# Norm factors of a hybrid decoder step as exp(-0.5 ln(mean + eps)) on ScalarE, instead of a root on ScalarE and a reciprocal on VectorE

## The chip, the cores and the metric

One core of a Trainium2 chip runs the whole program. The metric is the device time of that core in microseconds (us); lower is better. PE is TensorE, DVE is VectorE, ACT is ScalarE, POOL is GpSimd, SP is the engine that issues most of the transfers.

## The reference

One inference step of a one-layer decoder on 1024 prompt tokens and 8 sample tokens, 1032 columns in all, width 1024. All of it is float32. What matters here is where a norm stands:

```python
def rmsnorm(x, g):
    xf = x.astype(jnp.float32)
    y = xf * lax.rsqrt(jnp.mean(xf * xf, axis=-1, keepdims=True) + EPS)
    return (y * g.astype(jnp.float32)).astype(x.dtype)

h = rmsnorm(x, g_mix); z = h @ w_in            # q, k, v, two recurrent, three short-conv parts
merged = concatenate([rmsnorm(a_out, ...), rmsnorm(b_out, ...), rmsnorm(c_out, ...)])
x = x + merged @ w_out
up = rmsnorm(x, g_ffn) @ w_up
x = x + (silu(gate) * u) @ w_down              # after a causal conv over tokens
y = rmsnorm(x, g_final)
```

A is windowed attention (8 heads, softmax with exp), B a gated linear recurrence (sigmoid, tanh, exp, root, gelu), C a short gated convolution.

## The kernel before

Activations lie with features on the 128 partitions and tokens along the free dimension. The 1032 tokens are three tiles (t = 0, 1, 2) of TW = 344 columns. Weights come in 512 KB slots of 128x1024; ACT rounds each to a high part (`hi`, L550), DVE forms the remainder (`w_lo_ffn`, L869), and every product is three matmuls (high x high, high x low, low x high). A "job" is one block of 128 output features for one tile: 24 matmuls over eight chunks of the contraction.

The stages, in order of time in the profile: input projection (to about 137 us), attention with the remaining projection jobs filled in between (to about 258 us), output projection (24 jobs, o = 0 to 23, to about 353 us), feed-forward, in a loop for most of it (to about 1083 us), and the final stage, in which the last 24 down-projection groups, the final norm and the output interleave. Each engine runs its own hand-written queue, in program order; semaphores tie them. Nothing is reordered by a scheduler.

A norm goes like this. ACT squares the tile (`square`, L553, or `sq_x`, L581 and L585), DVE adds the squares over the chunks (`sq_tree`, L858 and L859), PE multiplies by a matrix of ones so that each partition has the column's sum (`task`, L1629), ACT takes sqrt(sum/width + eps) from PSUM (`root`, L558) and counts `read_a`, DVE inverts it in place (`reciprocal`, L863). There are 15 of these: x (input), B, A, C and X (ahead of the feed-forward), three tiles each. DVE's users of the factor come behind it in its own queue: `evac` (L891) multiplies PSUM by it, `a_scale`, `b_scale` and `c_scale` (L1138, L1131, L1179) scale the branches. PE waits on `read_a` only to reuse the PSUM bank of the sum.

At the end the same is written out again for the three tiles of the final norm: `fin_square` (L809), `fin_add` (L1443) and the sum on PE (L1798), `fin_root` (L820) on ACT, `fin_reciprocal` (L1432) on DVE, then `fin_scale` on DVE (L1447) or a multiplication on POOL (L521), and the output transfers. `fin_root(0)` and `fin_root(1)` stand in ACT's queue behind the third square of the following tile, `fin_root(2)` at its end. `fin_reciprocal(0)` and `(1)` stand in DVE's queue behind the fifth evacuation of the following tile.

The queues around three places matter in the prediction.

- Start. ACT: `root` of x tile 0, squares of tiles 1 and 2 (L585), `hi(3)`, `root` of tiles 1 and 2. DVE: reciprocal 0, evacuation of job 0, `sq_tree` of tile 1, `w_lo_ffn(2)` (which PE's job 6 needs), `sq_tree` of tile 2, and so on.
- Output projection. ACT at o = 3 and 4: `root` C1, `hi` of slot 23, square of C2; at o = 5 and 6: `merged_c(1)` (L680), `root` A2, `hi` of slot 25. DVE at o = 4: `w_lo_ffn` 23, `out_evac`, `sq_tree` C2, `ab_lo`, reciprocal C1, `c_scale(1)`; at o = 6: `w_lo_ffn` 25, `out_evac` (L1210), `c_lo(1)` (L1188). PE's job o = 8, the first of tile 1, needs `c_lo(1)` at its seventh chunk:

```python
if m == 0 and k == 6:
    pe.wait_ge(h_ready, X_SPLITS + 2 * t + 2)
```

- End. ACT: last square, `fin_root(2)`. DVE: two `fin_scale` of tile 1, `fin_reciprocal(2)`, eight `fin_scale`.

ScalarE evaluates its functions from a table. The program writes no loads of tables; they are put in by the toolchain ahead of an activation whose function needs another table, and show as ACT_TABLE_LOAD under that activation's line. L564 (start) and L830 (before the final stage) are one-column activations written only so that the table of the next roots is loaded early.

Of the kernel before, what the change touches and what calls it, by code (L numbers as in the profile page):

```python
# [29 lines left out]
P = 128  # L30
D = 1024
# [4 lines left out]
NT = 3  # L36
# [176 lines left out]
def build(nc, dram, outs):  # L213
    ctx = ExitStack()
    with ctx:
# [147 lines left out]
        task_done, read_a, read_v = sem("task_done"), sem("read_a"), sem("read_v")  # L363
# [14 lines left out]
        fin_sq_ready, fin_added, fin_sum_done, fin_root_done = sem("fin_sq_ready"), sem("fin_added"), sem("fin_sum_done"), sem("fin_root_done")  # L378
# [148 lines left out]
        def _(act):  # L527
# [36 lines left out]
            nc.scalar.activation(small[:, 63:64], eps[:, 0:1], ACT.Sqrt)  # L564
# [18 lines left out]
            root(("norm", "x", 0), rstd[:, tile(0)], D)  # L583
# [3 lines left out]
            root(("norm", "x", 1), rstd[:, tile(1)], D)  # L587
            root(("norm", "x", 2), rstd[:, tile(2)], D)
# [46 lines left out]
            for t in range(NT):  # L635
                root(("norm", "B", t), rstd_b[:, tile(t)], 2 * P)
# [61 lines left out]
            for i in range(UNITS):  # L698
                if i >= 2:
                    probs_t_copy(i - 2)  # L700
                if i == 8:
                    square_a(0)
                if i == 10:
                    act.wait_ge(kv_stored, 16 * 2)
                    root(("norm", "A", 0), rstd_a[0], HG * P)
                if i == 13:
                    square_c(0)
                    merged_ab(0)
                if i == 14:
                    root(("norm", "C", 0), rstd_c[0], 2 * P)  # L710
# [15 lines left out]
            root(("norm", "A", 1), rstd_a[1], HG * P)  # L726
            probs_t_copy(UNITS - 1)
            hi(OUT_SLOT0 + 3)
            for o in range(NT * KD):
                if o:  # L730
                    hi(OUT_SLOT0 + o + 3)
                if o == 2:
                    square_c(1)
                    merged_ab(1)
                if o == 4:
                    square_c(2)
                if o == 3:
                    square_a(2)
                    root(("norm", "C", 1), rstd_c[1], 2 * P)
                if o == 5:  # L740
                    merged_c(1)
                    root(("norm", "A", 2), rstd_a[2], HG * P)
                if o == 8:
                    root(("norm", "C", 2), rstd_c[2], 2 * P)
                if o == 9:
                    merged_ab(2)
                if o == 11:
                    merged_c(2)
                if o in X2_AT:
                    x2_hi(*X2_AT[o])  # L750
                if o == 18:
                    root(("norm", "X", 0), rstd[:, tile(0)], D)
            root(("norm", "X", 1), rstd[:, tile(1)], D)
            x2_hi(2, 0, KD)
            root(("norm", "X", 2), rstd[:, tile(2)], D)
# [74 lines left out]
            nc.scalar.activation(small[:, 62:63], eps[:, 0:1], ACT.Sqrt)  # L830
# [7 lines left out]
            for t in range(NT):  # L838
                for m in range(KD):
                    fin_square(t, m)  # L840
                    if t and m == 2:
                        fin_root(t - 1)
                    if t < NT - 2 or t == NT - 2 and m < FIN_POOL:
                        fin_gain(t, m)
            fin_root(NT - 1)
# [3 lines left out]
        def _(dve):  # L849
# [60 lines left out]
            reciprocal(("norm", "x", 0), rstd[:, tile(0)])  # L910
# [7 lines left out]
            reciprocal(("norm", "x", 1), rstd[:, tile(1)])  # L918
            evac(2, k_sb)
            evac(3, x_pad[:, 3:])  # L920
            reciprocal(("norm", "x", 2), rstd[:, tile(2)])
# [168 lines left out]
            for j in range(len(FIRST_JOBS), FILL_JOB0):  # L1090
                s, t = z_job(j)
                if 28 <= j < 30:
                    reciprocal(("norm", "B", j - 28), rstd_b[:, tile(j - 28)])
# [119 lines left out]
            for i in range(UNITS):  # L1213
# [3 lines left out]
                if i == 0:  # L1217
                    reciprocal(("norm", "B", NT - 1), rstd_b[:, tile(NT - 1)])
# [8 lines left out]
                if i == 10:  # L1227
                    reciprocal(("norm", "A", 0), rstd_a[0])
                    a_scale(0)
# [8 lines left out]
                if i == 14:  # L1238
                    reciprocal(("norm", "C", 0), rstd_c[0])
                    dve.wait_ge(w_lo_ready, OUT_SLOT0)  # L1240
                    w_lo_ffn(OUT_SLOT0)
# [14 lines left out]
            for o in range(NT * KD):  # L1256
# [9 lines left out]
                if o == 0:  # L1266
                    reciprocal(("norm", "A", 1), rstd_a[1])
                    w_lo_ffn(OUT_SLOT0 + 3)
# [8 lines left out]
                if o == 4:  # L1277
                    reciprocal(("norm", "C", 1), rstd_c[1])
                    c_scale(1)
                if o == 6:  # L1280
                    c_lo(1)
                if o == 7:
                    reciprocal(("norm", "A", 2), rstd_a[2])
                if o == 8:
                    a_scale(2)
                if o == 9:
                    reciprocal(("norm", "C", 2), rstd_c[2])
# [8 lines left out]
                if o == 20:  # L1296
                    reciprocal(("norm", "X", 0), rstd[:, tile(0)])
# [55 lines left out]
            reciprocal(("norm", "X", 1), rstd[:, tile(1)])  # L1353
            carry_in(0, pad_g)
            carry_in(1, pad_u)
            for f in range(len(FIRST_JOBS)):
                s, t = FIRST_JOBS[f]
                if f == 4:
                    reciprocal(("norm", "X", 2), rstd[:, tile(2)])
# [152 lines left out]
            for t in range(NT):  # L1512
                for m in range(KD):
# [3 lines left out]
                    if t and m == 4:  # L1517
                        fin_reciprocal(t - 1)
# [3 lines left out]
            fin_reciprocal(NT - 1)  # L1522
# [6 lines left out]
        def _(pe):  # L1529
# [255 lines left out]
            def fin_sum(n):  # L1785
# [10 lines left out]
                if t and ms[0] == 0:  # L1796
                    pe.wait_ge(fin_root_done, t)
# [112 lines left out]
```

## Time and profile before

| | |
|---|---|
| median of 3 runs | 1124.78 us (1124.31 to 1125.24) |
| profiled execution, its own time | 1124.28 us |
| its span, first to last instruction | 1122.5 us |
| PE busy | 1099.5 us, 98% |
| DVE busy | 795.8 us, 71% |
| ACT busy | 332.8 us, 30% |
| mean granted TensorE clock | 0.996 |

The profile is one execution. Between its span and its own time lie 1.78 us that no engine's record covers. "Idle before <-X" in a row means that the engine had nothing to do until X released it.

### The profile page before, as it was taken

The numbers are of one execution on the slowest core, as the hardware profiler recorded it, in microseconds if no ns is written. First come the engines' busy times: TensorE is split into PE (matmuls) and PEld (weight loads), VectorE is DVE, ScalarE is ACT, GpSimd is POOL, SyncE is SP. The second block draws the span as 40 slices with busy tenths as digits, with TensorE's granted clock in tenths as the row PEclk, the third lists the DMA queues.
The fourth block names the chain that finished last, engine by engine and source line by source line (L and its number), as shares of the span: only waits on it lengthen the run. The fifth ranks groups of instructions, "written<-read, shape, count | busy, mean of one in ns | idle before, by whom it ended". The sixth has DMA issues, their size and how long they took to land.

```text
span 1122.5 us, 18120 instructions
## 1 busy us (share of the span) xinstructions
PE 1099.5 (98%) x6996; PEld 1069.2 (95%) x6996; DVE 795.8 (71%) x1524; ACT 332.8 (30%) x538; POOL 18.8 (2%) x30
## 2 busy tenths in 40 slices
PE   7999999999999999999999999999999999999995
PEld 6999988888999999999999999999999999999994
DVE  6963788998977866757666667565666667576778
ACT  7443445576456211111111111111111111111243
POOL 0000000000000000000000000000000000000004
PEclk9999999999999999999999999999999999999998
DMA  6311210125442111111111111111111111111104
GB/s 250 103 38 34 94 39 20 38 77 201 140 147 79 39 57 39 40 54 47 47 37 56 50 44 37 56 37 56 37 56 37 56 37 42 52 53 42 38 16 151
DMA packets 25178, 72.17 MB, mean 64 GB/s; under 512 B 3472, under 2 KB 10000, under 8 KB 25104
## 3 DMA queue, kind: packets, MB, share of 16 engines
q1 hardware_dynamic: 24992, 71.45, 18.5%
q8 instruction: 28, 0.46, 0.2%
q10 hardware_dynamic: 144, 0.15, 0.1%
q14 instruction: 14, 0.11, 0.0%
HBM read 66.76 MB, written 5.87 MB: 65 GB/s over the span
## 4 chain that ended last, share of the span: by engine, by line
PE 90%; DVE 6%; ACT 1%; issue 1%; DMA 1%; SPq 0%; DVEq 0%; ACTq 0%
PE psum L1538 70%; PE psum L1745 7%; PE psum L1575 2%; PE psum L1604 2%; PE psum L1606 2%; PE psum L1605 2%; PE psum L1691 1%; PE psum L1641 1%; PE psum L1681 1%; DMA x_sb<-in_x 1%; PE psum L1629 1%; PE psum L1591 1%; DVE zb L1432 0%; DVE att L1443 0%; DVE zb L975 0%
## 5 line engine op out<-in xcount | busy, mean ns | idle before, releaser
L1538 PE MATMUL psum<-h_hi,w_hi 128*128 128x344 f32 x1176 | 379.2, 322 | 0.5 <-DVE zb L1308 0.5
L1538 PE MATMUL psum<-h_lo,w_hi 128*128 128x344 f32 x1176 | 376.2, 320 | 0.0
L1538 PE MATMUL psum<-h_hi,w_lo 128*128 128x344 f32 x1176 | 376.1, 320 | 0.0
L550 ACT ACTIVATE w_hi<-raw 128x1024 fp32r<-128x1024 f32 x88 | 93.1, 1058 | 447.6 <-PE psum L1538 424.2
L1538 PEld LDWEIGHTS psum<-h_hi,w_hi 128*128 128x128 f32 x1176 | 221.2, 188 | 1.9 <-issue 0.8
L1538 PEld LDWEIGHTS psum<-h_lo,w_hi 128*128 128x128 f32 x1176 | 221.1, 188 | 0.9
L1538 PEld LDWEIGHTS psum<-h_hi,w_lo 128*128 128x128 f32 x1176 | 221.4, 188 | 0.0
L1349 DVE TENSOR_TENSOR x_sb<-psum,x_sb 128x344 f32<-128x344 f32 x240 | 121.6, 515 | 79.6 <-PE psum L1538 79.5
L1538 PE MATMUL psum<-act_hi,w_hi 128*128 128x344 f32 x480 | 153.9, 321 | 1.0 <-DVE x_sb L1349 1.0
L1538 PE MATMUL psum<-act_hi,w_lo 128*128 128x344 f32 x480 | 154.5, 322 | 0.0
L1538 PE MATMUL psum<-act_lo,w_hi 128*128 128x344 f32 x480 | 153.7, 320 | 0.0
L869 DVE TENSOR_TENSOR w_lo<-raw,w_hi 128x1024 fp32r<-128x1024 f32 x87 | 106.1, 1219 | 8.8 <-ACT w_hi L550 8.7
L1310 DVE TENSOR_TENSOR zb<-psum,zb 128x336 f32<-128x336 f32 x44 | 22.4, 508 | 114.2 <-PE psum L1538 111.3
L1538 PEld LDWEIGHTS psum<-act_hi,w_hi 128*128 128x128 f32 x480 | 90.3, 188 | 1.3 <-DVE x_sb L1349 1.3
L1538 PEld LDWEIGHTS psum<-act_lo,w_hi 128*128 128x128 f32 x480 | 90.4, 188 | 0.0
L1538 PEld LDWEIGHTS psum<-act_hi,w_lo 128*128 128x128 f32 x480 | 90.2, 188 | 0.0
L1308 DVE TENSOR_TENSOR zb<-psum,zb 128x344 f32<-128x344 f32 x88 | 44.7, 511 | 28.3 <-PE psum L1538 27.2
L975 DVE SCALAR_TENSOR_TENSOR zb<-zb,const 128x1048 f32<-128x1048 f32 x43 | 56.3, 1310 | 5.5 <-DVE zb L974 0.2
L977 DVE SCALAR_TENSOR_TENSOR zb<-zb,const 128x1024 f32<-128x1024 f32 x43 | 55.3, 1285 | 5.5 <-DVE zb L975 0.2
L766 ACT ACTIVATE act_hi<-zb 128x1032 fp32r<-128x1032 f32 x20 | 21.4, 1068 | 96.3 <-DVE zb L1338 92.2
L759 ACT ACTIVATE zb<-zb 128x1048 f32<-128x1048 f32 x22 | 23.8, 1081 | 79.1 <-DVE zb L979 79.1
L642 ACT ACTIVATE att<-att,small 128x256 f32<-128x256 f32 (+1 forms) x64 | 30.9, 484 | 42.3 <-DVE small L1033 42.3
(240 smaller groups left out, 1560.7 us busy)
## 6 DMA issues: line engine op xcount, KB each, us to landing
raw<-in_w SPq DMA_DIRECT2D x106, 512.0 KB, 3.2
x_sb<-in_x SPq DMA_DIRECT2D x8, 516.0 KB, 4.9
out_y<-x_sb SPq DMA_DIRECT2D x12, 344.0 KB, 2.5
x_sb<-in_x SPq DMA_DIRECT2D x2, 1376.0 KB, 11.4
x_sb<-in_x SPq DMA_DIRECT2D x4, 344.0 KB, 5.4
zb<-in_ck SPq DMA_DIRECT2D x1, 512.0 KB, 3.6
zb<-in_cv SPq DMA_DIRECT2D x1, 512.0 KB, 4.5
out_k_old<-in_k_keep SPq DMA_DIRECT2D x1, 508.0 KB, 5.8
```

What stands on the lines that cost most here:

```text
L550: nc.scalar.activation(split_hi[split_of(s)][:, :], raw[s % RAW][:, :], ACT.Copy).then_inc(w_hi_ready, 1)
L642: nc.scalar.activation(probs[b][:, c, low:], probs[b][:, c, low:], ACT.Exp, bias=neg_max[b][:, c:c + 1], accum_out=sums[b][:, c:c + 1])
L759: nc.scalar.activation(y_g, y_g, ACT.Silu).then_inc(silu_done, 1)
L869: V.tensor_tensor(split_lo[split_of(s)][:, :], raw[s % RAW][:, :], f32(split_hi[split_of(s)][:, :]), ALU.subtract).then_inc(w_lo_ready, 1)
L975: link(V.scalar_tensor_tensor(out=tmp, in0=pad[:, 1:1 + YC], scalar=w(1), in1=tmp, op0=ALU.mult, op1=ALU.add))
L977: V.scalar_tensor_tensor(out=out[:, 0:SEQ], in0=pad[:, 2:2 + SEQ], scalar=w(2), in1=tmp[:, 0:SEQ], op0=ALU.mult, op1=ALU.add)
L1308: V.tensor_tensor(pad[:, 2 + t * TW:2 + (t + 1) * TW], src, scale, ALU.mult).then_inc(job_read, 1)
L1349: V.tensor_tensor(x_sb[:, m, tile(t)], down_ps[d % 4], x_sb[:, m, tile(t)], ALU.add).then_inc(down_read, 1)
L1538: ins = mm(out, a, b, start=(at == 0), stop=(at == n - 1))
L1575: ins = mm(first_ps[f], a, b[:, k, tile(t)], start=(at == 0), stop=(at == 3 * KD - 1))
L1604: mm(out, wh, h_hi[:, k, tile(t)], start=(k == 0), stop=False)
L1745: ins = mm(out, a, b, start=(at == 0), stop=(at == 3 * KD - 1))
```

## The change

Every `root` becomes a `factor`: ACT takes the logarithm of the same expression into the same place, counts `read_a` as before, waits for itself, and takes exp(-0.5 v) in place, which counts a new semaphore. DVE's reciprocal is gone; a wait on that semaphore stands where it was. In the final norm `fin_reciprocal` and its two places in DVE's queue are gone altogether, and the second activation of ACT counts `fin_rstd_ready`. The two one-column activations ask for Ln where they asked for Sqrt. The recurrence keeps its own Sqrt.

```diff
-            def root(name, dst, width):
+            def factor(name, dst, width):
                 act.wait_ge(task_done, done_at(name))
-                nc.scalar.activation(dst, (side_ps if name in SIDE else task_ps)[:, 0:TW], ACT.Sqrt, bias=eps[:, 0:1],
+                nc.scalar.activation(dst, (side_ps if name in SIDE else task_ps)[:, 0:TW], ACT.Ln, bias=eps[:, 0:1],
                                      scale=1.0 / width).then_inc(read_a, 1)
+                act.wait_ge(read_a, read_at(name))
+                nc.scalar.activation(dst, dst, ACT.Exp, scale=-0.5).then_inc(rstd_ready, 1)
...
-            nc.scalar.activation(small[:, 63:64], eps[:, 0:1], ACT.Sqrt)
+            nc.scalar.activation(small[:, 63:64], eps[:, 0:1], ACT.Ln)
...
-            def fin_root(t):
+            def fin_factor(t):
                 act.wait_ge(fin_sum_done, sum(u <= t for u, _ in FIN_GROUPS))
-                nc.scalar.activation(rstd[:, tile(t)], task_ps[:, 0:TW], ACT.Sqrt, bias=eps[:, 0:1],
-                                     scale=1.0 / D).then_inc(fin_root_done, 1)
+                nc.scalar.activation(rstd[:, tile(t)], task_ps[:, 0:TW], ACT.Ln, bias=eps[:, 0:1],
+                                     scale=1.0 / D).then_inc(fin_log_done, 1)
+                act.wait_ge(fin_log_done, t + 1)
+                nc.scalar.activation(rstd[:, tile(t)], rstd[:, tile(t)], ACT.Exp, scale=-0.5).then_inc(fin_rstd_ready, 1)
...
-            nc.scalar.activation(small[:, 62:63], eps[:, 0:1], ACT.Sqrt)
+            nc.scalar.activation(small[:, 62:63], eps[:, 0:1], ACT.Ln)
...
-            def reciprocal(name, dst):
-                dve.wait_ge(read_a, read_at(name))
-                link(V.reciprocal(dst, dst))
+            def factor_wait(name):
+                dve.wait_ge(rstd_ready, read_at(name))
...
-            def fin_reciprocal(t):
-                dve.wait_ge(fin_root_done, t + 1)
-                V.reciprocal(rstd[:, tile(t)], rstd[:, tile(t)]).then_inc(fin_rstd_ready, 1)
...
-                    if t and m == 4:
-                        fin_reciprocal(t - 1)
...
-            fin_reciprocal(NT - 1)
             dve.wait_ge(fin_rstd_ready, NT)
```

All calls of `root` and `reciprocal` are renamed in place; PE's wait on `fin_root_done` is one on `fin_log_done`.

## Rows read from the trace of the kernel before

**Rows 1.** Part 1 of the page: busy us, share, instructions.
```profile
PE 1099.5 (98%) x6996; PEld 1069.2 (95%) x6996; DVE 795.8 (71%) x1524; ACT 332.8 (30%) x538; POOL 18.8 (2%) x30
```

**Rows 2.** ACT's groups by line and shape: busy us, mean ns, idle before.
```profile
L809 ACT ACTIVATE att<-x_sb 128x344 f32<-128x344 f32 x7 | 3.4, 487 | 2.0 <-DVE x_sb L1427 2.0
...
L558 ACT ACT_TABLE_LOAD x4 | 5.1, 1283 | 0.1
```

**Rows 3.** ACT's timeline (start, us, instruction), exp and ln of the decay constants.
```profile
39.38 1.28 ACT L591 ACT_TABLE_LOAD   x1
...
40.89 1.28 ACT L592 ACT_TABLE_LOAD   x1
```

**Rows 4.** ACT's timeline around two roots, in attention (A0) and after (A1).
```profile
210.48 1.28 ACT L558 ACT_TABLE_LOAD   x1
...
212.34 1.28 ACT L642 ACT_TABLE_LOAD   x1
213.63 0.51 ACT L642 ACTIVATE att<-att,small 128x256 f32<-128x256 f32 x1
...
258.00 1.28 ACT L558 ACT_TABLE_LOAD   x1
261.56 0.55 ACT L558 ACTIVATE zb<-psum,eps 128x344 f32<-128x344 f32 x1 [2.27 <-PE psum L1629]
```

**Rows 5.** ACT's timeline at the start, squares of tiles 1 and 2.
```profile
25.63 0.55 ACT L558 ACTIVATE zb<-psum,eps 128x344 f32<-128x344 f32 x1 [0.73 <-PE psum L1629]
26.07 4.89 ACT L585 ACTIVATE zb<-x_sb 128x2752 f32<-128x2752 f32 x2
```

**Rows 6.** DVE's timeline at the start: reciprocal, first tree, remainder of slot 2.
```profile
27.07 2.29 DVE L863 RECIPROCAL zb<-zb 128x344 f32<-128x344 f32 x1
...
29.83 2.49 DVE L858 TENSOR_TENSOR zb<-zb 128x1376 f32<-128x1376 f32 x2
...
32.79 1.31 DVE L869 TENSOR_TENSOR act_lo<-raw,act_hi 128x1024 fp32r<-128x1024 f32 x1
```

**Rows 7.** PE's timeline at the start of job 6.
```profile
34.16 0.42 PE L1538 MATMUL psum<-h_hi,act_hi 128*128 128x344 f32 x1 [0.32 <-DVE act_lo L869]
```

**Rows 8.** ACT's timeline in the output projection: C1 and slot 23, A2 and slot 25.
```profile
278.01 1.05 ACT L550 ACTIVATE act_hi<-raw 128x1024 fp32r<-128x1024 f32 x1
...
288.13 0.53 ACT L558 ACTIVATE zb<-psum,eps 128x344 f32<-128x344 f32 x1
288.56 1.05 ACT L550 ACTIVATE w_hi<-raw 128x1024 fp32r<-128x1024 f32 x1
```

**Rows 9.** DVE's timeline there: remainder 23, c_scale(1), remainder 25, c_lo(1).
```profile
280.65 1.22 DVE L869 TENSOR_TENSOR act_lo<-raw,act_hi 128x1024 fp32r<-128x1024 f32 x1
...
286.25 1.06 DVE L1179 SCALAR_TENSOR_TENSOR zb<-zb,const 128x344 f32<-128x344 f32 x2
...
289.64 1.23 DVE L869 TENSOR_TENSOR w_lo<-raw,w_hi 128x1024 fp32r<-128x1024 f32 x1 [0.76 <-ACT w_hi L550]
...
291.21 0.94 DVE L1188 TENSOR_TENSOR h_lo<-zb,h_hi 128x344 fp32r<-128x344 f32 x2
```

**Rows 10.** PE's timeline at the first matmul of job o = 8.
```profile
291.03 0.32 PE L1745 MATMUL psum<-h_hi,w_hi 128*128 128x344 f32 x1
```

**Rows 11.** ACT's timeline at the end: root of tile 1, last square, last root.
```profile
1104.06 0.53 ACT L820 ACTIVATE zb<-psum,eps 128x344 f32<-128x344 f32 x1
...
1110.64 0.49 ACT L809 ACTIVATE att<-x_sb 128x344 f32<-128x344 f32 x1 [0.58 <-DVE x_sb L1427]
1112.54 0.55 ACT L820 ACTIVATE zb<-psum,eps 128x344 f32<-128x344 f32 x1 [1.42 <-PE psum L1798]
```

**Rows 12.** DVE's timeline at the end: the last two reciprocals, the last eight scalings.
```profile
1106.47 2.29 DVE L1432 RECIPROCAL zb<-zb 128x344 f32<-128x344 f32 x1
...
1113.12 2.30 DVE L1432 RECIPROCAL zb<-zb 128x344 f32<-128x344 f32 x1
1115.46 3.99 DVE L1447 SCALAR_TENSOR_TENSOR x_sb<-x_sb,const,zb 128x344 f32<-128x344 f32 x8
```

More of the change, by code:

```diff
@@ L582, in _ @@
                     hi(2)
-            root(("norm", "x", 0), rstd[:, tile(0)], D)
+            factor(("norm", "x", 0), rstd[:, tile(0)], D)
             for t in range(1, NT):
@@ L586, in _ @@
             hi(3)
-            root(("norm", "x", 1), rstd[:, tile(1)], D)
-            root(("norm", "x", 2), rstd[:, tile(2)], D)
+            factor(("norm", "x", 1), rstd[:, tile(1)], D)
+            factor(("norm", "x", 2), rstd[:, tile(2)], D)
             act.wait_ge(lam_ready, 1)
@@ L635, in _ @@
             for t in range(NT):
-                root(("norm", "B", t), rstd_b[:, tile(t)], 2 * P)
+                factor(("norm", "B", t), rstd_b[:, tile(t)], 2 * P)
             def exps(u):
@@ L704, in _ @@
                     act.wait_ge(kv_stored, 16 * 2)
-                    root(("norm", "A", 0), rstd_a[0], HG * P)
+                    factor(("norm", "A", 0), rstd_a[0], HG * P)
                 if i == 13:
@@ L709, in _ @@
                 if i == 14:
-                    root(("norm", "C", 0), rstd_c[0], 2 * P)
+                    factor(("norm", "C", 0), rstd_c[0], 2 * P)
                 if i == 15:
@@ L725, in _ @@
             hi(OUT_SLOT0 + 2)
-            root(("norm", "A", 1), rstd_a[1], HG * P)
+            factor(("norm", "A", 1), rstd_a[1], HG * P)
             probs_t_copy(UNITS - 1)
@@ L738, in _ @@
                     square_a(2)
-                    root(("norm", "C", 1), rstd_c[1], 2 * P)
+                    factor(("norm", "C", 1), rstd_c[1], 2 * P)
                 if o == 5:
                     merged_c(1)
-                    root(("norm", "A", 2), rstd_a[2], HG * P)
+                    factor(("norm", "A", 2), rstd_a[2], HG * P)
                 if o == 8:
-                    root(("norm", "C", 2), rstd_c[2], 2 * P)
+                    factor(("norm", "C", 2), rstd_c[2], 2 * P)
                 if o == 9:
@@ L751, in _ @@
                 if o == 18:
-                    root(("norm", "X", 0), rstd[:, tile(0)], D)
-            root(("norm", "X", 1), rstd[:, tile(1)], D)
+                    factor(("norm", "X", 0), rstd[:, tile(0)], D)
+            factor(("norm", "X", 1), rstd[:, tile(1)], D)
             x2_hi(2, 0, KD)
-            root(("norm", "X", 2), rstd[:, tile(2)], D)
+            factor(("norm", "X", 2), rstd[:, tile(2)], D)
             def silu(n, i=None):
@@ L909, in _ @@
             x_split(2, range(KD))
-            reciprocal(("norm", "x", 0), rstd[:, tile(0)])
+            factor_wait(("norm", "x", 0))
             evac(0, k_sb)
@@ L917, in _ @@
             evac(1, x_pad[:, 3:])
-            reciprocal(("norm", "x", 1), rstd[:, tile(1)])
+            factor_wait(("norm", "x", 1))
             evac(2, k_sb)
             evac(3, x_pad[:, 3:])
-            reciprocal(("norm", "x", 2), rstd[:, tile(2)])
+            factor_wait(("norm", "x", 2))
             evac(4, k_sb)
@@ L1092, in _ @@
                 if 28 <= j < 30:
-                    reciprocal(("norm", "B", j - 28), rstd_b[:, tile(j - 28)])
+                    factor_wait(("norm", "B", j - 28))
                 if s in LX_SLOTS:
@@ L1217, in _ @@
                 if i == 0:
-                    reciprocal(("norm", "B", NT - 1), rstd_b[:, tile(NT - 1)])
+                    factor_wait(("norm", "B", NT - 1))
                 if i == 2:
@@ L1227, in _ @@
                 if i == 10:
-                    reciprocal(("norm", "A", 0), rstd_a[0])
+                    factor_wait(("norm", "A", 0))
                     a_scale(0)
@@ L1238, in _ @@
                 if i == 14:
-                    reciprocal(("norm", "C", 0), rstd_c[0])
+                    factor_wait(("norm", "C", 0))
                     dve.wait_ge(w_lo_ready, OUT_SLOT0)
@@ L1266, in _ @@
                 if o == 0:
-                    reciprocal(("norm", "A", 1), rstd_a[1])
+                    factor_wait(("norm", "A", 1))
                     w_lo_ffn(OUT_SLOT0 + 3)
@@ L1277, in _ @@
                 if o == 4:
-                    reciprocal(("norm", "C", 1), rstd_c[1])
+                    factor_wait(("norm", "C", 1))
                     c_scale(1)
@@ L1282, in _ @@
                 if o == 7:
-                    reciprocal(("norm", "A", 2), rstd_a[2])
+                    factor_wait(("norm", "A", 2))
                 if o == 8:
@@ L1286, in _ @@
                 if o == 9:
-                    reciprocal(("norm", "C", 2), rstd_c[2])
+                    factor_wait(("norm", "C", 2))
                 if o == 10:
@@ L1296, in _ @@
                 if o == 20:
-                    reciprocal(("norm", "X", 0), rstd[:, tile(0)])
+                    factor_wait(("norm", "X", 0))
             V.memset(pad_g[:, 0:2], 0.0)
@@ L1352, in _ @@
             w_lo_ffn(FFN_SLOT0 + 2)
-            reciprocal(("norm", "X", 1), rstd[:, tile(1)])
+            factor_wait(("norm", "X", 1))
             carry_in(0, pad_g)
@@ L1358, in _ @@
                 if f == 4:
-                    reciprocal(("norm", "X", 2), rstd[:, tile(2)])
+                    factor_wait(("norm", "X", 2))
                 ffn_evac(FFN_JOB0 + f, t, (pad_g, pad_u)[s], None, first_ps[f])
```

10 lines of the change are left out of this document (5 added, 5 removed).

## The prediction, made before the changed kernel was run

> **What bounds the kernel now.** I read the page's first part, then PE's waits, then the timelines of the three engines around every norm. PE is busy for 1099.5 of 1122.5 us, DVE for 71% and ACT for 30% [rows 1]. So neither the 18 reciprocals of DVE nor the spare time of ACT is worth anything by itself. Time moves only where a factor, or something queued behind it, is what PE next waits for, and after PE's last matmul, where the end is a chain of ACT, DVE and the last transfers. The reader should take three such places from the rows. At the start PE's job 6 is released by DVE [rows 7]. In the output projection job o = 8 needs a product of DVE with little to spare [rows 9, 10]. At the end the last root, the last reciprocal and eight scalings stand in a line with nothing beside them [rows 11, 12]. The feed-forward loop, from about 390 to 1045 us, has no norm in it and is untouched.
>
> **What goes and what comes.** A reciprocal of 128x344 takes 2.30 us [rows 12] (2.29 at the start [rows 6]). Eighteen of them go, 41 us of DVE. Ln replaces the root with the same operands, 0.55 us [rows 4], and I cost that at nothing: same shape, same source, same bias; a different price would have to come from the function, between -0.1 and +0.1 us by the spread of ACT's rows on this shape. The added Exp is SBUF to SBUF, 128x344, with immediate operands, as the square of L809 in that form: 0.49 us [rows 2]. Eighteen make 8.8 us of ACT.
>
> **The table loads** decide the rest. Each takes 1.283 us [rows 2]. Where two activations with different tables follow each other, a load stands between them: Exp, then Ln, in the decay constants, have one each [rows 3]. With a look ahead, one table for both would have saved the second load; there is none, so the table is picked for the function at hand, and the one picked for Exp does not hold Ln. Whether the one picked for Ln holds Exp, no row shows, because what follows that Ln is a sigmoid. Both bounds, then. If it holds Exp, a factor needs no load between its halves, and the factor is ready 0.49 us after the logarithm. If it does not, 1.28 + 0.49 = 1.77 us after it, and the next Ln needs a load again. I take the second, because in rows 3 the two functions are already fetched by separate loads; the first remains a rival.
>
> The Trainium skill ("ScalarE: Activation LUTs", Table sets: the hidden batching unit) says that ln followed by exp is one load, since one set holds both. Its page "ScalarE activation tables: per-element evaluation and per-set limits" (Table sets in the compiler and the runtime) says that loads are placed by the greedy longest run. By that, the pair in rows 3 should have had one load; it has two, so for this program the trace speaks against the second rule and leaves the first open. By the pages the sum would be that of the first rival below.
>
> With two tables I count the loads along ACT's queue: 20 become 46. ACT grows by 26 x 1.28 + 8.8 = 42 us to about 375 us, still a third of the span. Not all of it is late. In attention (A0, C0) a root already has a load on either side, because exps follow [rows 4]; the Exp only takes the place of the second load's user, and 0.49 us is all that comes. And a load is issued ahead of its activation's wait: at A1 it ran at 258.00 while the sum came at 261.56 [rows 4]. So the load ahead of Ln is hidden wherever ACT is early, and the one between Ln and Exp never is.
>
> **Start.** Root 0 ran at 25.63, the squares of tiles 1 and 2 from 26.07 [rows 5]. With the load and Exp the squares begin 1.8 us later, at 27.9, and the first of the two ends at 27.9 + 2.45 = 30.3. DVE, without its reciprocal, would be free earlier (factor at 27.95, evacuation until 28.5), but its tree of tile 1 must wait for that square: 30.35 for 29.83 [rows 6]. Everything behind shifts by 0.5: the remainder of slot 2 from 32.79 to 33.3 [rows 6], and PE's job 6, which it releases, from 34.16 to 34.65 [rows 7]. Cost **0.5 us**, and PE has no later idle time in which to win it back. Bounds 0.3 and 0.8. The roots of tiles 1 and 2 are each later by 3.05 us of ACT, but their users on DVE lose a reciprocal apiece, so no evacuation comes after PE wants its bank.
>
> **Recurrence and attention.** The B factors come ready 2 us before the evacuations that share the queue, and exps wait for DVE anyway. A0 and C0 move the exps by at most 0.49 us, with several us to PE's transposes; DVE gets each factor earlier than with its reciprocal. Cost 0. If the cover were gone, 0.5 us each.
>
> **Output projection.** Here A1, C1, A2, C2 and X0 had no load between them and now have two each, 2 x 1.28 + 0.49 = 3.05 us in ACT's queue per factor. Behind C1 stands slot 23: its high part moves from 278.01 [rows 8] to 281.05, and DVE's remainder, which waits for it 1.05 us later, from 280.65 [rows 9] to 282.15. From there to c_scale(1) it was 5.60 us with the reciprocal [rows 9] and is 3.27 without, so c_scale(1) starts at 285.4, which is 0.85 us early. merged_c(1) and A2 follow: Ln at 288.13 - 0.85, and behind it slot 25 at 288.56 [rows 8] - 0.85 + 3.05 = 290.8. The remainder of slot 25 waited for exactly that and goes from 289.64 to 291.85, and c_lo(1) behind it ends not at 292.15 but at 294.4 [rows 9]. PE starts job 8 at 291.03 [rows 10] and reaches the seventh chunk 18 matmuls of 0.157 us later, at 293.85. It now waits about **0.5 us**. Bounds: 0, if DVE is freed by a little more than I reckon, and 1.35, if the 0.85 us of earliness is not there. A1, C2, X0, X1 and X2 I followed in the same way; the shifted high parts still arrive more than 1 us ahead of PE's need. Cost 0.
>
> **End.** ACT's queue is nearly full in tile 1 of the final norm, and factor 0 adds 1.77 us to it, in place of 2.29 us of DVE two groups later: even. Factor 1 adds 3.05 us behind 1104.06 [rows 11], so it ends at 1107.65; the next square and the addition of it end at 1108.65, and DVE's next evacuation then starts where the reciprocal until 1108.76 [rows 12] had let it. Even again. The last square ends at 1111.13 and the sum comes at 1112.54 [rows 11]: the load ahead of Ln, 1.28 us, just fits. From the end of the root to the first scaling it was 2.34 us [rows 12] and 0.03 to start; now load, Exp and two gaps are 1.83. Gain **0.5 us**. Bounds: a loss of 0.8, if that load isn't hidden, and a gain of 0.6.
>
> **Sum** against the profiled execution (1124.28 us, of which 1122.5 are the span): +0.5 + 0.5 - 0.5 = +0.5, so 1124.8. The median of the runs is 0.5 above the profiled execution, which makes 1125.3.
>
> **Rivals.** *One table for both (Ln's table holds Exp).* For: nothing in rows 3 excludes it. Against: rows 3 show separate picks. Then loads fall from 20 to 12. Start: the squares are 0.5 late, but the tree of tile 1 starts at 29.0 and PE's idle 0.32 us [rows 7] goes, -0.3. Output projection 0. End: DVE is no longer held by reciprocal 1 until 1108.76, which lets the last evacuations, squares and sums come earlier by between 0 and 2.29 us, I take 1.0 because PE's last groups are themselves only just done; and the last factor is ready 0.5 after Ln, not 2.3: -1.8. Together -3.1, so 1121.2 in the profile, **1121.7** as a median.
>
> *ScalarE's queue holds PE (slower).* The same place as above, and the point from which it decides is c_lo(1) ending after about 295.6, a stall of 1.75 us. It comes if DVE's earliness is eaten by waits for ACT (square of C2 behind slot 23) and if the pair of C2 pushes slots 27 and 28 as well: 1.35 + about 1.0 there, 0.5 at the start, and the last load unhidden, +0.8: +3.65, **1128.4**.
>
> *A load costs more than its row.* If a load after an activation also had a gap g, it would cost g at the start, 4 g at job 8 (two factors) and g at the end, and already g = 0.3 us would make the change slower by over 0.2%. Rows 4 speak against it: load at 212.34, next activation at 213.63. The Trainium skill ("ScalarE: Activation LUTs", What ACT_TABLE_LOAD costs) has a drain of about 1380 ns with each load; with it the sum would be about +8.8 us, 1134.
>
> **Chances.** Two tables as worked out 0.58, one table 0.25, ACT's queue holds PE 0.13, costlier loads 0.02, something else 0.02. The likeliest has its own range of 1123.8 to 1127.0. About 0.2%, 2.2 us, can be told from no change; faster by more is the one-table case and a little of the first, 0.27; slower by more is the two slow ones and a tail, 0.16; within it 0.57. The range takes in the one-table case below and goes to 1127.3 above.
>
> **What would show it.** Right: 46 loads on ACT; Exp of 0.49 us, 1.28 us behind each Ln; job 6 at about 34.6; an idle of PE near 293.9 released by c_lo; the last scalings starting 1.8 us after Ln's end; DVE busy about 755 us. Wrong: 12 loads, or a PE wait in the output projection over 2 us, or gaps behind loads.

## The result, and the profile after

The changed kernel takes 1126.3 us (median of 20 runs, 1126.0 to 1127.4), the kernel before 1124.68 us in the same series (20 runs). The ratio is 1.0014, with a 95% interval of 1.0008 to 1.002: a loss of 1.6 us, less than the 0.2% that the chances take as the bound. 1125.3 was predicted, so the forecast "within 0.2%" came out, 1.0 us too low. The profiled execution took 1126.79 us, of which 1125.0 are the span; before, 1124.28 and 1122.5. All executions but one ran at a mean granted clock of 0.994 or more; the one, of the experiment with the final norm on one table, had 0.558 and took 1811.2 us, and it stands in no interval here.

Part 1 of the page of the changed kernel, in the columns of [rows 1]:

```profile
PE 1101.1 (98%) x6996; PEld 1070.2 (95%) x6996; DVE 757.0 (67%) x1506; ACT 374.7 (33%) x582; POOL 18.5 (2%) x30
```

ACT has 41.9 us more and DVE 38.8 us less. Of 582 instructions on ACT, 46 are table loads, where [rows 2] belonged to a kernel with 20. ACT's loads that stand under the lines of a factor (L558 is Ln and L561 Exp of the fifteen norms, L822 and L825 those of the final norm), with busy us, mean ns and idle before:

```profile
L561 ACT ACT_TABLE_LOAD x15 | 19.2, 1283 | 0.3
L558 ACT ACT_TABLE_LOAD x14 | 18.0, 1283 | 0.2
...
L825 ACT ACT_TABLE_LOAD x3 | 3.8, 1283 | 0.1
L822 ACT ACT_TABLE_LOAD x2 | 2.6, 1283 | 0.0
```

Every Exp of the eighteen has a load of its own, and so has every Ln but two: the first and the one of final tile 0, whose tables the one-column activations had loaded. So Ln and Exp come from two tables here, as the likeliest case had it.

Where the 2.51 us between the two profiled executions arise is best read from points that both programs have. The points are PE's first matmul, one matmul near 258 us (end of attention), one near 1063 us (late in the feed-forward), the start of the last root or Ln, the first of the eight last scalings, and the end of the span. The third column is the kernel with one table, whose run is the first experiment.

| stretch, us | before | after | one table |
|---|---|---|---|
| start to PE's first matmul | 7.45 | 7.81 | 7.64 |
| to the matmul near 258 | 250.68 | 251.57 | 250.27 |
| to the matmul near 1063 | 805.25 | 806.48 | 805.37 |
| to the last root or Ln | 49.16 | 49.89 | 47.63 |
| to the first of the last scalings | 2.92 | 2.38 | 1.10 |
| to the end of the span | 7.04 | 6.87 | 6.89 |
| outside the span | 1.78 | 1.79 | 1.74 |
| sum | 1124.28 | 1126.79 | 1120.64 |

The first row depends on when the input lands and differs from run to run whatever the change (8.14 in one of the experiments). The rest says: +0.9 at the start, +1.2 in the middle, +0.7 and -0.5 in the final stage. The two profiled executions lie further apart (2.51 us) than the medians (1.6 us): the one before is 0.4 below its median, the one after 0.5 above.

The timelines of the three engines at the three places follow (start, us, instruction, idle before), in each fence first the start, then the output projection, then the end. ACT's, against [rows 5, 8, 11]:

```profile
26.23 0.55 ACT L558 ACTIVATE zb<-psum,eps 128x344 f32<-128x344 f32 x1 [0.97 <-PE psum L1626]
26.80 1.28 ACT L561 ACT_TABLE_LOAD   x1
28.09 0.49 ACT L561 ACTIVATE zb<-zb 128x344 f32<-128x344 f32 x1
28.49 4.88 ACT L587 ACTIVATE zb<-x_sb 128x2752 f32<-128x2752 f32 x2
...
277.80 1.34 ACT L553 ACTIVATE att<-zb 128x1376 f32<-128x1376 f32 x1
...
282.71 1.05 ACT L550 ACTIVATE act_hi<-raw 128x1024 fp32r<-128x1024 f32 x1
...
288.15 0.87 ACT L682 ACTIVATE h_hi<-zb 128x344 fp32r<-128x344 f32 x2 [2.78 <-DVE zb L1183]
...
292.59 1.04 ACT L550 ACTIVATE w_hi<-raw 128x1024 fp32r<-128x1024 f32 x1
...
1108.16 0.55 ACT L822 ACTIVATE zb<-psum,eps 128x344 f32<-128x344 f32 x1
1108.73 1.28 ACT L825 ACT_TABLE_LOAD   x1
1110.03 0.49 ACT L825 ACTIVATE zb<-zb 128x344 f32<-128x344 f32 x1
1110.42 0.44 ACT L811 ACTIVATE psum<-x_sb 128x344 f32<-128x344 f32 x1
...
1114.35 1.28 ACT L822 ACT_TABLE_LOAD   x1
1115.75 0.55 ACT L822 ACTIVATE zb<-psum,eps 128x344 f32<-128x344 f32 x1
```

DVE's, against [rows 6, 9, 12]:

```profile
31.01 2.50 DVE L862 TENSOR_TENSOR zb<-zb 128x1376 f32<-128x1376 f32 x2 [1.88 <-ACT zb L587]
...
283.79 1.23 DVE L873 TENSOR_TENSOR act_lo<-raw,act_hi 128x1024 fp32r<-128x1024 f32 x1 [1.60 <-ACT act_hi L550]
...
287.06 1.06 DVE L1183 SCALAR_TENSOR_TENSOR zb<-zb,const 128x344 f32<-128x344 f32 x2
...
293.67 1.23 DVE L873 TENSOR_TENSOR w_lo<-raw,w_hi 128x1024 fp32r<-128x1024 f32 x1 [3.99 <-ACT w_hi L550]
...
295.24 0.93 DVE L1192 TENSOR_TENSOR h_lo<-zb,h_hi 128x344 fp32r<-128x344 f32 x2
...
1110.90 0.52 DVE L1443 TENSOR_TENSOR att<-psum,att 128x344 f32<-128x344 f32 x1 [2.09 <-ACT psum L811]
...
1118.13 3.99 DVE L1447 SCALAR_TENSOR_TENSOR x_sb<-x_sb,const,zb 128x344 f32<-128x344 f32 x8 [1.55 <-ACT zb L825]
```

PE's, against [rows 7, 10]:

```profile
34.21 0.82 PE L1626 MATMUL psum<-zb,ones 128*128 128x344 f32 x2 [0.47 <-DVE zb L863]
...
35.37 0.43 PE L1535 MATMUL psum<-h_hi,act_hi 128*128 128x344 f32 x1 [0.35 <-DVE act_lo L873]
...
295.15 0.32 PE L1742 MATMUL psum<-h_hi,w_lo 128*128 128x344 f32 x1
296.23 0.43 PE L1742 MATMUL psum<-h_hi,w_hi 128*128 128x344 f32 x1 [0.75 <-DVE h_lo L1192]
296.49 0.32 PE L1742 MATMUL psum<-h_lo,w_hi 128*128 128x344 f32 x1
...
1101.18 0.85 PE L1795 MATMUL psum<-att,ones 128*128 128x344 f32 x2 [0.45 <-DVE att L1443]
...
1109.82 0.32 PE L1535 MATMUL psum<-h_hi,w_lo 128*128 128x344 f32 x1
1111.47 0.85 PE L1795 MATMUL psum<-att,ones 128*128 128x344 f32 x2 [1.33 <-DVE att L1443]
1111.89 0.58 PE L1535 MATMUL psum<-h_hi,w_hi 128*128 128x344 f32 x1
...
1114.29 1.42 PE L1795 MATMUL psum<-att,ones 128*128 128x344 f32 x4 [1.03 <-DVE att L1443]
```

**Start.** The Exp begins 0.01 us behind its load: no gap. DVE now waits 1.88 us for the square of tile 1 where it had a reciprocal to do, and PE waits twice, for the tree (0.47) and for the remainder (0.35), where it waited once. Job 6 begins 35.37 - 7.81 = 27.56 us after PE's first matmul. It was 34.16 [rows 7] - 7.45 = 26.71: +0.85.

**Output projection.** Slot 25 comes late on ACT (292.59), its remainder late on DVE after 3.99 us idle, and job o = 8 stops until the second `c_lo(1)` is done (295.24 + 0.93 = 296.17). The records give PE 0.75 us of idle time there. The cost is more: behind the matmul at 295.15 the next two would have come at 295.31 and 295.47, since matmuls start every 0.157 us there. The second of them came at 296.49. That is 1.02 us.

**End.** The load at 1114.35 fits ahead of the last Ln, and from that Ln to the first scaling it is 1118.13 - 1115.75 = 2.38 us for 2.92: the gain of 0.54 is real. But PE waits 1.33 us at 1111.47 for the addition of a square (1110.90 on DVE, 1110.42 on ACT) that stands behind factor 1, and its last group, from 1111.89 on, stands behind that. The last group of the kernel before (its last matmul at 1108.68) stood behind no such wait:

```profile
1102.84 0.85 PE L1798 MATMUL psum<-att,ones 128*128 128x344 f32 x2 [0.20 <-DVE att L1443]
...
1107.31 0.74 PE L1798 MATMUL psum<-att,ones 128*128 128x344 f32 x2
...
1108.68 0.32 PE L1538 MATMUL psum<-h_hi,w_lo 128*128 128x344 f32 x1
...
1111.08 1.43 PE L1798 MATMUL psum<-att,ones 128*128 128x344 f32 x4 [2.08 <-DVE att L1443]
```

### The profile page after: what moved, and what is told of

It reads as the page before. It is cut to its first block, busy times and chain, and to the rows that moved or that the text cites. A ratio compares the mean times of both kernels' runs of the same rounds, so it can differ in the third digit from the quotient of the medians.

```text
span 1125.0 us, 18146 instructions
## 1 busy us (share of the span) xinstructions
PE 1101.1 (98%) x6996; PEld 1070.2 (95%) x6996; DVE 757.0 (67%) x1506; ACT 374.7 (33%) x582; POOL 18.5 (2%) x30
## 4 chain that ended last, share of the span: by engine, by line
PE 89%; DVE 5%; ACT 3%; issue 2%; DMA 1%; SPq 0%; DVEq 0%; ACTq 0%
PE psum L1535 69%; PE psum L1742 5%; PE psum L1572 4%; PE psum L1601 2%; PE psum L1602 2%; PE psum L1603 2%; PE psum L1678 1%; PE psum L1688 1%; PE psum L1638 1%; DMA raw<-in_w 1%; PE psum L1626 1%; PE psum L1588 1%; ACT w_hi L550 0%; DVE zb L979 0%; PE psum L1795 0%
```

## The experiments

The first four divide the question: what the table choice is worth, and what each group of norms costs when it alone is changed. They share 27 runs of the kernel before (median 1124.84 us).

**One table.** The changed kernel, with the loads written by hand, so that Ln and Exp use one set that holds both. Each other function has its own load written ahead of it.

```diff
+            nc.scalar.preload_act_table_set("natural_log_exp_and_others")
             nc.scalar.activation(small[:, 63:64], eps[:, 0:1], ACT.Ln)
...
+                nc.scalar.preload_act_table_set("exp_and_others")
+                nc.scalar.preload_act_table_set("sqrt_and_others")
+                nc.scalar.preload_act_table_set("gelu_apprx_tanh_and_others")
...
+            nc.scalar.preload_act_table_set("sigmoid_and_others")
+            nc.scalar.preload_act_table_set("sigmoid_and_others")
+            nc.scalar.preload_act_table_set("natural_log_exp_and_others")
...
+            nc.scalar.preload_act_table_set("silu_and_others")
...
+            nc.scalar.preload_act_table_set("natural_log_exp_and_others")
             nc.scalar.activation(small[:, 62:63], eps[:, 0:1], ACT.Ln)
```

> The changed kernel with its table loads written out by hand: one table that holds both Ln and Exp for every norm, the others as before, 12 loads in place of 46. Theory A (the loads between Ln and Exp, and ahead of the next Ln, are the whole cost of the change): all three delays go, and the end gains the reciprocal. Sum of the record for this case: -3.1 us against the kernel before, a median near 1121.7, ratio 0.997. Job 6 of PE at 33.8 to 34.2, no idle of PE ahead of c_lo in job 8, last eight scalings 1.1 us after Ln begins. Rival B (the second activation and the semaphore between the halves cost as much as the loads): little is won back, a median between 1124 and 1126.

Measured: 1120.5 us (5 runs, 1120.07 to 1120.97), ratio 0.9961 (0.9948 to 0.9975). That is 4.3 us faster than before and 5.8 faster than the change. It is the fastest version of this study. Its profile has 12 loads. ACT's timeline at the start and at the end:

```profile
26.64 0.49 ACT L561 ACTIVATE zb<-zb 128x344 f32<-128x344 f32 x1
27.04 4.88 ACT L588 ACTIVATE zb<-x_sb 128x2752 f32<-128x2752 f32 x2
...
1103.51 0.53 ACT L830 ACTIVATE zb<-psum,eps 128x344 f32<-128x344 f32 x1
1104.07 0.49 ACT L833 ACTIVATE zb<-zb 128x344 f32<-128x344 f32 x1
1104.64 0.46 ACT L819 ACTIVATE psum<-x_sb 128x344 f32<-128x344 f32 x1
...
1110.91 0.55 ACT L830 ACTIVATE zb<-psum,eps 128x344 f32<-128x344 f32 x1 [1.42 <-PE psum L1804]
```

The whole factor takes 1.13 us of ACT's queue (1103.51 to 1104.64), without a load, and the square behind it is not late (41.36 us behind the point near 1063, for 41.84 before). So a set with both functions exists and works; the loads that are put in automatically don't pick it. The Trainium skill ("ScalarE: Activation LUTs", Table sets: the hidden batching unit) counts one load for ln and exp: this run agrees once the set is asked for by name, and the changed kernel, with 46 loads, disagrees as long as it is not. The Trainium skill ("ScalarE: Activation LUTs", What ACT_TABLE_LOAD costs) has 1283 ns for a load, and every row here has the same; it adds a drain of about 1380 ns, and that shows in none of these rows (in the changed kernel the load lasts until 28.08 and the Exp begins at 28.09).

**Only the three norms of the input.** The kernel before, with the new factor for x tiles 0 to 2 alone (this kernel, the next two and that of the last factor differ in two tuples that say which norms go by Ln and Exp, and in which of the two one-column activations asks for Ln).

```diff
+BY_LN = (('x', 0), ('x', 1), ('x', 2))
+FIN_BY_LN = ()
...
+                ln = name[1:] in BY_LN
-                nc.scalar.activation(dst, (side_ps if name in SIDE else task_ps)[:, 0:TW], ACT.Sqrt, bias=eps[:, 0:1],
+                nc.scalar.activation(dst, (side_ps if name in SIDE else task_ps)[:, 0:TW], ACT.Ln if ln else ACT.Sqrt, bias=eps[:, 0:1],
                                      scale=1.0 / width).then_inc(read_a, 1)
+                if ln:
+                    act.wait_ge(read_a, read_at(name))
+                    nc.scalar.activation(dst, dst, ACT.Exp, scale=-0.5).then_inc(rstd_ready, 1)
```

> The kernel before with only the three input norms changed to Ln and Exp. Theory A: the squares behind the first factor begin 1.8 to 2.1 us later, the tree of tile 1 by 0.8 to 1.2, and PE's job 6 by 0.85: +0.85 us. Rival (the later job 6 in the profile of the changed kernel is mostly that execution's later arrival of its input, 0.36 us, and of the rest little remains): +0.5 us or less, as the record had it.

Measured: 1125.86 us (11 runs), ratio 1.0009 (1.0 to 1.0018). PE's timeline:

```profile
33.84 0.82 PE L1644 MATMUL psum<-zb,ones 128*128 128x344 f32 x2 [0.46 <-DVE zb L869]
...
35.00 0.42 PE L1553 MATMUL psum<-h_hi,act_hi 128*128 128x344 f32 x1 [0.35 <-DVE act_lo L882]
```

Job 6 comes 35.00 - 7.65 = 27.35 us after the first matmul, +0.64. The same two waits are there as in the changed kernel. The +0.85 of the changed kernel has another 0.24 us in it, by which the sum of tile 0 itself came later: Ln stands 18.42 us after the first matmul there, 18.21 here, and the root 18.18 before. The one-table kernel has 18.42 too, but the kernel with the loads put back and the one with lag 4 (both below) have 18.16, so that part goes with an execution and not with the change. The median is 1.0 us above that of the kernel before, more than the +0.64 of the trace, and its interval holds both. Part of it may be the mix of executions: 7 of these 11, but 15 of the 27 before, had a mean granted clock of 0.995 or less, and in the kernel before those 15 are longer by 0.9 us (medians 1125.56 and 1124.65).

**Only the output projection** (A1, C1, A2, C2, X0, X1, X2).

```diff
+BY_LN = (('A', 1), ('C', 1), ('A', 2), ('C', 2), ('X', 0), ('X', 1), ('X', 2))
+FIN_BY_LN = ()
```

> The kernel before with only A1, C1, A2, C2, X0, X1, X2 changed. Theory A: PE waits 0.75 us for c_lo(1) in the first job of tile 1, and the wait costs it about 0.27 us more than its idle time, since the shift of PE's times grew by 1.0 us over that place: +1.0 us. Rival (the wait costs only its idle time): +0.75. The record had +0.5. In all of them nothing else in the stage costs.

Measured: 1125.45 us (11 runs), ratio 1.0007 (0.9998 to 1.0016). One new wait of PE in its timeline, the one of job 8:

```profile
294.98 0.43 PE L1760 MATMUL psum<-h_hi,w_hi 128*128 128x344 f32 x1 [0.73 <-DVE h_lo L1201]
```

Across that place its profile falls 1.00 us behind the kernel before (the second matmul behind the wait is at 295.25 for 294.03, the job began at 291.25 for 291.03), as the changed kernel does by 1.02. So the stall comes from this group alone. Which factor of the group does it was not tried apart; the queues in the profile say C1 and A2.

**Only the final norm.**

```diff
+BY_LN = ()
+FIN_BY_LN = (0, 1, 2)
```

> The kernel before with only the three final norms changed. Theory C: the factor of tile 1 holds the square behind it in ScalarE's queue, and PE's queue has the sum over that square ahead of its last group of matmuls, so the last group starts about 3 us later than PE could and the last Ln comes 0.7 us later than the last root did; the end after it gains 0.5: +0.2 us. Rival (the record: both delays are even with the reciprocals they replace): -0.5 us.

Measured: 1124.64 us (11 runs), ratio 0.9996 (0.9987 to 1.0005): -0.2 us, with an interval from about -1.5 to +0.6, so the median alone excludes neither "no change" nor the -0.5 of the sum. The trace says more. PE's timeline has the same wait as the changed kernel, to the hundredth:

```profile
1109.68 0.85 PE L1813 MATMUL psum<-att,ones 128*128 128x344 f32 x2 [1.33 <-DVE att L1458]
```

and the last Ln stands 49.91 us behind the common point near 1063, for 49.16 before. The three medians together give +1.0 + 0.6 - 0.2 = +1.4 us, against 1.6 for the whole change; the three traces give 0.64 + 1.00 + 0.2 = 1.8. Both are as near as these intervals allow.

The second series (the kernel before at 1124.77 us) asks what it is about the loads, and what it is at the end.

**The loads put back.** The one-table kernel with a load of that same table ahead of each Ln (but those whose table a one-column activation had loaded) and of each Exp. There are 45 loads in its profile. The functions read the same set as in the one-table kernel; only the time of the loads is back.

```diff
                 act.wait_ge(task_done, done_at(name))
+                if name != ("norm", "x", 0):
+                    nc.scalar.preload_act_table_set("natural_log_exp_and_others")
...
                 act.wait_ge(read_a, read_at(name))
+                nc.scalar.preload_act_table_set("natural_log_exp_and_others")
```

> one_table with the same one table loaded again, needlessly, wherever the changed kernel has a load (33 of them more, at each half of each factor but the first Ln). Functions, results and order stay those of one_table. Theory A (the time of the loads is the whole difference): all of it goes back, job 6 late, PE idle about 0.75 us ahead of c_lo(1), last scalings 2.4 us after Ln begins: the time of the changed kernel, 1126.3. Rival (which table an activation reads from, or where Exp and Ln come from, matters as well): clearly below that, near 1122 to 1125.

Measured: 1126.47 us (11 runs), ratio 1.0016 (1.0007 to 1.0025). It is the changed kernel again, 1126.3. PE's waits (us in total, times, longest):

```profile
PE psum L1810 <- DVE att L1458: 2.8, 3, 1.3
...
PE psum L1757 <- DVE h_lo L1207: 0.9, 2, 0.7
...
PE psum L1641 <- DVE zb L878: 0.5, 1, 0.5
```

All three waits of the change are back. What the loads cost is therefore their time in ACT's queue, not which table they bring.

**The final norm with one table.** The kernel before with `FIN_BY_LN = (0, 1, 2)` and hand-written loads; the fifteen other norms keep root and reciprocal. The loads of all other functions are written by hand as well (left out below).

```diff
+BY_LN = ()
+FIN_BY_LN = (0, 1, 2)
...
+            nc.scalar.preload_act_table_set("natural_log_exp_and_others")
+            nc.scalar.activation(small[:, 62:63], eps[:, 0:1], ACT.Ln)
```

> The kernel before with only the three final norms changed, and with Ln and Exp there from one table. Splits the gain of one_table by place. Theory from its rows: of its gain against the kernel before, 0.3 to 0.4 us came up to the feed-forward (PE's idle ahead of job 6 gone), 1.5 us by the time of the last Ln (the reciprocal of tile 1 no longer holds VectorE) and 1.8 us after it: here -3.3 us, a median near 1121.4. Rival (the earlier reciprocals off VectorE matter too): less than -2.5 us here.

Measured: 1121.05 us (median of the five runs from 1120.93 to 1121.52; the sixth is the one of 1811.2 us), ratio 0.9968 (0.9955 to 0.9981), 3.7 us below before, where all norms gave 4.3. Up to the point near 1063 its profile is even with the kernel before (1055.99 us from the first matmul, for 1055.93), so its other loads neither win nor cost anything by then. Its last Ln stands 47.62 us behind the common point (49.16 before) and its first scaling 1.10 us behind that (2.92). So nearly all of what the form can win is won at the end, by three of the eighteen factors.

**Only the last factor.**

```diff
+BY_LN = ()
+FIN_BY_LN = (2,)
```

> The kernel before with only the very last norm factor (tile 2 of the final norm) as Ln and Exp, with separate tables. The load ahead of Ln runs while PE sums, the one between the halves does not: 1.83 us from the end of Ln to the first scaling in place of 2.34: -0.5 us, last Ln at the same place as the last root. Rival: the load ahead of Ln starts late and pushes it, 0 to +0.8 us.

Measured: 1124.52 us (11 runs), ratio 0.9998 (0.9989 to 1.0007), so -0.25 against the 0.5 expected, and not told apart from either 0 or -0.5. Its profile has the gain from Ln to scaling (from 1113.60 to 1115.98, 2.38 us), and a loss ahead of it. PE's timeline:

```profile
1111.29 2.28 PE L1813 MATMUL psum<-att,ones 128*128 128x344 f32 x4 [2.09 <-DVE att L1458]
```

The same four sums took 1.43 us before. The windows of this kernel (stretch, us, busy time of PE, PEld, DVE, ACT and POOL, granted clock, DMA share, GB/s) name the reason in this execution:

```profile
1110.00:1112.00 2.00, 0.71 (x2) 0.59 (x3) 2.00 (x4) 1.40 (x3) 2.00 (x4) 0.93 0.09 32
1112.00:1114.00 2.00, 1.56 (x3) 0.33 (x1) 1.29 (x2) 1.03 (x2) 2.00 (x2) 0.50 0.49 175
```

The granted clock falls to 0.50, its lower level of 1.2 GHz, while the last sums run: it is 0.72 in the half microsecond from 1111.5, and 0.50 from 1112.0 on. In the kernel before it was still 1.00 from 1112.5 to 1113.0, when the sums had ended (1112.51), so its fall met none of them:

```profile
1112.00:1114.00 2.00, 0.51 (x2) 0.00 (x0) 1.96 (x2) 0.55 (x1) 2.00 (x3) 0.78 0.48 176
```

**The sum behind the last group.** The changed kernel with `FIN_LAG`, the number of groups by which a sum of squares trails in PE's queue, at 4. The sum of square (2, 0-3) then stands behind the last down-projection group and not ahead of it. If PE's order is what turns ACT's delay into time, this wins most of it back; if ACT and DVE alone are late, it wins nothing. All sums of the final norm move by one group with it.

```diff
-FIN_LAG = 3
+FIN_LAG = 4
```

> The changed kernel with PE's sums over squares one group of matmuls later in PE's queue (lag 4 for 3), so that the sum over the first squares of tile 2 stands behind PE's last group and not ahead of it. Theory C (that sum, held by the square behind factor 1, is what delays the last group): the last group follows the one before it without idle time, the last evacuation and Ln come 0.5 us earlier, a median near 1125.8. Rival (the last Ln is late because of ScalarE and VectorE alone): PE's last group earlier, Ln where it is in the changed kernel, 1126.3.

Measured: 1125.73 us (11 runs), ratio to before 1.0009 (1.0 to 1.0018), 0.6 us below the changed kernel. PE's timeline:

```profile
1109.92 0.32 PE L1535 MATMUL psum<-h_hi,w_lo 128*128 128x344 f32 x1
1110.94 0.84 PE L1795 MATMUL psum<-att,ones 128*128 128x344 f32 x2 [0.70 <-DVE att L1443]
...
1113.25 1.43 PE L1795 MATMUL psum<-att,ones 128*128 128x344 f32 x4 [1.47 <-DVE att L1443]
```

The last group ends at about 1110.1, ahead of the wait, and the last Ln stands 49.30 us behind the common point, for 49.89 with the old order and 49.16 before. Of the 0.73 us that the final stage had lost ahead of the last Ln, 0.59 are back. The two kernels' intervals against before overlap, so the trace carries this more than the medians do.

## Why the prediction was right and where it was not

*Bound and sign.* PE stayed the bound, and nearly all of the change came through the three places named. The forecast band of 2.2 us either way is wide beside the effect: no change at all would have lain in it too. What the run tests is the three terms, and by the traces the third came out with the other sign. 38.8 us less on DVE won nothing by itself. Everything outside those places (recurrence, attention, feed-forward) stayed even, but for some 0.2 us between 258 us and job 8 (1.23 - 1.02). Over the whole stretch from 258 to 1063 us the kernel with lag 4 has 1.20 and the one with the loads put back 1.03; no run here tells where the 0.2 come from.

*Tables and loads.* 46 loads of 1.283 us, Exp of 0.49, ACT 374.7 us busy for about 375, DVE 757.0 for about 755: as worked out. The reading of rows 3 held, but the reason must be put more exactly. The toolchain picks a set for the function at hand. That says nothing on whether a set with both exists, and the one-table kernel shows that it does. The two separate loads of rows 3 are no sign against it. The rival "one table" gave 1121.7; that kernel measured 1120.5. Of its terms the start was -0.4 for -0.3 and the end after Ln -1.82 for -1.8. What DVE's freedom won ahead of the last Ln was 1.53, where I took 1.0 between 0 and 2.29.

*Start, +0.5.* The mechanism was right, the size slightly low. It was +0.64 in the run that isolates it, and +0.59 in the kernel with the loads put back (34.73 - 7.43 = 27.30 us to job 6). 0.05 is from ACT's queue: root to squares was 0.44 us, and Ln, load and Exp take 2.26, which is 1.82 more and not 1.77 (28.49 - 26.23). The rest, under 0.1 us, is spread over the chain behind it. The 0.85 of the profiled execution includes 0.24 that is not the change's.

*Output projection, +0.5.* The place and the releaser were right, and so, as the queues show it, were the two factors; the term was mis-sized: 1.02 us, inside its bounds of 0 and 1.35. Two parts of it were missing. First, I charged each factor 3.05 us of ACT. It takes 3.24: from the square at 277.80 to slot 23 at 282.71 are 4.91 us, where it was 278.01 - 276.34 = 1.67 before. From `merged_c` at 288.15 to slot 25 at 292.59 are 4.44, where it was 288.56 - 287.35 = 1.21. Half of the 0.19 is an overlap: records of successive activations overlap by about 0.1 us (square at 276.34 for 1.34 and root at 277.59 in the kernel before), and a load between the two gives that up. The other half is gaps of 0.01 to 0.02 us at each end of a load and 0.02 us more for Ln. The load between the halves gives up no overlap, since Ln and Exp have none without it either (1103.51 + 0.53 = 1104.04, Exp at 1104.07 in the one-table kernel). Two factors make 0.37 us. Second, I took the difference of two times for the stall, but a first matmul after a wait needs 0.26 us to the next and not 0.157: 0.10. The first reckoning, unrounded, was 294.4 - 293.85 = 0.55, and 0.55 + 0.37 + 0.10 = 1.02.

*End, -0.5.* This is the step that failed, in the part "Factor 1 adds 3.05 us ... Even again". I followed ACT's delay into DVE's evacuations, and there it was even. I did not follow it into PE's queue, where the sum of square (2, 0-3) stands ahead of PE's last down-projection group and waits for the addition of the square behind factor 1. PE stood 1.33 us for it, and the last group, its evacuation and the last sums came after. In the kernel before, DVE's reciprocal had made the last sums late by other means (idle of 2.08 us in place of 1.03), so of the 1.8 us by which the last group was late (its last matmul began 47.08 us behind the point near 1063, for 45.30) 0.73 reached the last Ln. The kernel that moves the sum behind the group has that back but for 0.14. Factor 0, "even" in the prediction as well, had a small part in the 1.8: PE waits 0.45 us at 1101.18 for the addition of a square behind it. Before, that sum did not wait; the next one did, for 0.20 (1102.84). The next one stands 39.78 us behind the point near 1063, for 39.46, so 0.3 of the 1.8 us were there ahead of factor 1. The second part of the step, the gain from Ln to the first scaling, was 0.54 us as predicted, with the load hidden. Together the final stage came out at 0.73 - 0.54 = +0.2 in place of -0.5, and in the traces that is the largest part of the miss, ahead of the 0.5 at job 8.

*Rivals.* "ScalarE's queue holds PE" named 1128.4. Its mechanism is what happened at job 8, at 1.0 us and not 2.35, since most of DVE's earliness was there: `c_scale(1)` began at 287.06, 0.81 us later than in [rows 9], while PE was late by 1.4 us just ahead of the stall (0.36 of input, 0.85 at the start, 0.2 behind). That is 0.6 us early, for 0.85 reckoned, and the missing part is the 0.2 by which ACT's pair of loads took longer (the term of the output projection above). Slots 27 and 28 held nothing up. "A load costs more than its row" fell: behind a load stand 0.01 to 0.02 us, and in ACT's queue two loads and an Exp took 3.24 for 3.05.

## What to carry to other kernels

A reciprocal moved from DVE to ACT as an Exp paid here only where nothing else ran beside the factor's chain, and clearly only once Ln and Exp shared a table. So look in the trace for a load between the two, and if there is one, load the set that holds both by name. Here that turned a loss of 1.6 us into a gain of 4.3, and three of the eighteen factors alone gave 3.7. When an engine's queue grows, follow each shifted instruction into every queue that waits for it, the bound engine's order above all: a wait that stands ahead of the last real work of PE costs even where all producers look even.

## What was not expected of the hardware

A table load between two activations that don't wait for each other costs its 1.283 us, the overlap of about 0.1 us that their records otherwise have, and gaps of 0.01 to 0.02 us at its ends: 3.24 us for two loads and an Exp, where the rows added up to 3.05. Between an Ln and an Exp that waits for it there was no overlap to lose.

PE's idle time in the records is less than what a stall costs. Matmul records are 0.32 us long and start every 0.157 us, and the first after a wait takes 0.26 to the next: 0.75 us of idle were 1.02 us of time (0.16 by which a record outlasts the step to the next, and 0.10 behind the wait).

In the kernel with only the last factor changed, PE stood idle for 2.09 us just ahead of its last work, the granted clock went to 0.50 while the last four sums ran, and they took 2.28 us and not 1.43. Behind the same wait in three other profiles (2.08 us before, 2.13 with only the input's norms changed, 2.09 with only the output projection's) the clock was 1.00 until the sums had ended, and they took 1.42 to 1.43 us, as in the changed kernel behind a wait of 1.03 us. So it is one profile of four. The executions without a profile to look into have only their mean granted clock: in the two series 26 of 56 of the kernel before had 0.995 or less, and they are longer by 0.7 to 0.9 us, while all 20 of the changed kernel had 0.996 or more. That fits a clock that often falls early enough to meet the last sums, but no trace of such an execution of the kernel before shows it. It makes the last sums of a kernel with a bare end uncertain by 0.85 us, more than the 0.5 us that was looked for there.
